# Late choice of PSUM banks, a norm weight applied to expert rows, and other small moves in an eight-core transformer layer

**Profile.** How to read it: one execution, slowest core, us unless ns; L and a number is a source line. 1 busy time by engine, 2 the same in 40 slices (tenths; PEclk the granted TensorE clock), 3 DMA queues, 4 the chain that set the end, 5 groups by cost and what they waited for, 6 DMA issues and landing times.

```text
span 4573.3 us, 87528 instructions; the slowest of 8 cores (4473.6 to 4573.3 us)
## 1 busy us (share of the span) xinstructions
PE 3561.5 (78%) x36192; PEld 2097.5 (46%) x36224; DVE 2331.3 (51%) x4499; ACT 1808.9 (40%) x3195; POOL 491.5 (11%) x487
## 2 busy tenths in 40 slices
PE   2778778786887877788878789776688898886887
PEld 1344344453455443455545445444455555553333
DVE  3655565454656555556545455543222222226998
ACT  3454345252545433355534244422122322223554
POOL 0000000010100001000001010011000000005774
PEclk9888888797998888799989798856899999998999
DMA  7698896363446445255536345333689978757986
GB/s 211 154 190 192 198 193 123 94 141 99 101 86 139 103 105 134 90 96 99 125 98 146 97 80 88 106 104 118 177 224 237 250 209 219 223 166 236 263 261 203
DMA packets 496171, 706.27 MB, mean 154 GB/s; under 512 B 224416, under 2 KB 342560, under 8 KB 483232
## 3 DMA queue, kind: packets, MB, share of 16 engines
q1 hardware_dynamic: 382192, 527.73, 39.5%
q0 software_dynamic: 113584, 172.88, 21.8%
HBM read 547.17 MB, written 309.42 MB: 187 GB/s over the span
## 4 chain that ended last, share of the span: by engine, by line
PE 58%; DVE 17%; DMA 8%; ACT 7%; issue 6%; POOL 1%; another core or an unknown queue 1%; SPq 1%; DVEq 0%; POOLq 0%; ACTq 0%
PE psA L480 55%; DVE arena L508 8%; DVE arena L516 6%; ACT arena L495 6%; PE psA L483 3%; DMA arena<-nam 3%; DVE arena L505 2%; DMA y_d<-arena 1%; ACT arena L502 1%; DMA arena<-wq 1%; DMA arena<-x 1%; POOL arena L508 1%; DMA arena<-y_d 1%; DVE arena L512 1%
## 5 line engine op out<-in xcount | busy, mean ns | idle before, releaser
L480 PE MATMUL psA<-arena 128*128 128x512 bf16 (+16 forms) x33504 | 3328.6, 279 | 751.8 <-DVE arena L508 318.5
L480 PEld LDWEIGHTS psA<-arena 128*64 128x64 bf16 (+3 forms) x33504 | 1882.1, 121 | 2091.2 <-issue 1487.1
L495 ACT ACTIVATE arena<-psA 128x256 f32<-128x256 f32 (+7 forms) x1392 | 941.8, 700 | 1220.3 <-PE psA L480 1133.6
L495 ACT ACTIVATE arena<-arena 128x1024 bf16<-128x1024 f32 (+7 forms) x968 | 565.9, 593 | 643.5 <-DVE arena L516 360.5
L508 DVE TENSOR_TENSOR arena<-arena 128x1024 bf16<-128x1024 bf16 (+11 forms) x1144 | 632.1, 565 | 256.7 <-ACT arena L495 181.6
L508 DVE TENSOR_TENSOR arena<-psA,arena 128x256 bf16<-128x256 f32 (+2 forms) x704 | 350.0, 497 | 586.3 <-ACT arena L495 548.1
L502 ACT CAST arena<-psA 128x512 bf16<-128x512 f32 x512 | 296.8, 586 | 794.0 <-PE psA L480 757.3
L516 DVE SCALAR_TENSOR_TENSOR arena<-psA,arena 128x512 f32<-128x512 f32 (+1 forms) x448 | 304.0, 679 | 369.9 <-PE psA L480 350.4
L483 PE MATMUL psA<-arena 128*128 128x128 bf16 (+1 forms) x2688 | 273.3, 253 | 245.6 <-DVE arena L512 89.5
L505 DVE CAST arena<-psA 128x512 bf16<-128x512 f32 x256 | 176.9, 691 | 486.8 <-PE psA L480 468.1
L516 DVE SCALAR_TENSOR_TENSOR arena<-arena 128x512 f32<-128x512 bf16 (+4 forms) x384 | 351.0, 916 | 142.6 <-ACT arena L495 116.7
(11 more groups left out here) (20 smaller groups left out, 288.7 us busy)
## 6 DMA issues: line engine op xcount, KB each, us to landing
arena<-x SPq DMA_DIRECT2D x128, 512.0 KB, 4.1
yr_d<-arena SPq DMA_DIRECT2D x192, 256.0 KB, 4.0
wg_b<-w_eg POOLq DMA_DIRECT2D x32, 1024.0 KB
wu_b<-w_eu POOLq DMA_DIRECT2D x32, 1024.0 KB
wd_b<-w_ed POOLq DMA_DIRECT2D x32, 1024.0 KB
x_d<-arena SPq DMA_DIRECT2D x64, 512.0 KB, 4.5
arena<-wg_b SPq DMA_DIRECT2D x32, 1024.0 KB, 6.2
arena<-wu_b SPq DMA_DIRECT2D x32, 1024.0 KB, 6.9
```

Of the source, the lines that this page charges most:

```text
L480: return lambda e: e.matmul(o, lhsT=l, rhs=rr, start=st, stop=sp, skip_group_check=True)
L495: nd = node("act", [lambda e: e.activation(out=o, in_=i, func=func, **kw)], r, w, c_act(n))
```

**Old kernel.**

- time, median of 3 runs: 4615.3 us (4610.4 to 4636.0)
- the profiled execution's own time: 4576.2 us
- its span on the slowest core: 4573.3 us
- spans of the 8 cores: 4473.6 to 4573.3 us
- busy, of the span: PE 78%, DVE 51%, ACT 40%, POOL 11%
- chain that ended last: PE 58%, DVE 17%, DMA 8%, ACT 7%, issue 6%

**Computes.**

```python
h = rms_norm(x, g_attn)
q, k, v = split(einsum('bsd,de->bse', h, w_qkv))
qa = rms_norm(q[:, :8], q_norm_na) * scale          # and ka, with k_norm_na
out_a = neighbourhood_attention(qa, ka, v[:, :8], rpb_na)   # 8 x 16 window, softmax(qk + bias)
qb = rope(rms_norm(q[:, 8:], q_norm_dil), pos) * scale      # and kb
out_b = mixture of dilated windows ((128, 1), (512, 4), (2048, 16)), weighted by softmax of their lse
x = x + concat(rms_norm(out_a, g_out_na), rms_norm(out_b, g_out_dil)) @ w_o
# hierarchical MoE on hf = rms_norm(x, g_ffn): top-1 group of 4, then top-2 of its 8 experts
a = silu(hf @ w_gate[e]) * (hf @ w_up[e])            # D 1024 -> 512
y = y + gates[:, e:e + 1] * (a @ w_down[e])
x = x + y
gate = sigmoid(rms_norm(x, g_ple) @ w_ple_gate)
return x + gate * (p_l @ w_ple_proj)                 # p_l: 256 wide
```

**Patch.**

- `gbank` returns a `Bank` without a number and a `Late` view. `schedule` gives it a physical bank when the node that opens it is chosen, the one that is free first; the instruction is built from `now(...)` afterwards. The durations that `schedule` assumes are also altered.
- The norm weight `g_ffn` is no longer multiplied on each token (a DVE operation with a broadcast row); the per-token scale goes to ACT, and 8 tensor-scalars multiply the transposed rows of each expert.
- The bias table holds -1e30 where masked, so the load of a mask table and the multiply by it go.
- The reciprocal root of the q and k statistics is spread over partitions by one matmul for each block of 512 where there were two: high and low halves lie in different rows of one bf16 tile.
- Two sets of shape registers, set ahead; `expert` is cut in an upper and a lower half with keys of their own; `yE` is a ring of 8.
- Keys move: projections of pair 0 of a sequence are spread like the others, norm tiles come a pair earlier, and the last sequence's `wo_chunk(c)` goes among the attention of its last pair.
- Expert weights and `p` come in another layout from the host; `p` arrives transposed, so that its transposes and copies go from the last part, and the copy of the transposed rows there goes from DVE to ACT.
- `x_ring` grows from 3 to 4, `xt_ring` from 1 to 2, `p_ring` shrinks from 6 to 5.

```diff
+class Bank:
+
+
+    def __init__(self, pool):
+        self.pool = pool
+        self.phys = None
+        self.users = []
+        self.left = 0
+        self.free = 0.0
+
+class Late:
+
+
+    def __init__(self, bank, aps, steps=()):
+        self.bank = bank
+        self.aps = aps
+        self.steps = steps
+
+    def __getitem__(self, key):
+        return Late(self.bank, self.aps, self.steps + (lambda a: a[key],))
+
+    def bitcast(self, dt):
+        return Late(self.bank, self.aps, self.steps + (lambda a: a.bitcast(dt),))
+
+    def rearrange(self, pat, **kw):
+        return Late(self.bank, self.aps, self.steps + (lambda a: a.rearrange(pat, **kw),))
+
+    def now(self):
+        a = self.aps[self.bank.phys]
+        for f in self.steps:
+            a = f(a)
+        return a
+
+def now(a):
+    return a.now() if isinstance(a, Late) else a
+
...
+        for b in list(reads) + list(writes):
+            if b.vb is not None and b.vb not in n.vbs:
+                n.vbs.append(b.vb)
+                if not b.vb.users:
+                    assert n.opens is None and eng == "pe"
+                    n.opens = b.vb
+                b.vb.users.append(n)
...
+        def bank_for(n):
+            best = None
+            k = 0
+            for q in n.opens.pool:
+                v = held.get(q)
+                if v is not None and v.left:
+                    continue
+                k += 1
+                t = 0.0 if v is None else v.free + 90.0
+                if best is None or t < best[0]:
+                    best = (t, q)
+            if best is None or (k < 2 and n.idx != opener[first]):
+                return None
+            return best
+
...
+        def pick_pe():
+            f = free["pe"]
+            while wait["pe"] and wait["pe"][0][0] <= f:
+                r, i = heap_pop(wait["pe"])
+                ready_pe.append(i)
+                ready_pe.sort()
+            best = None
+            for i in ready_pe:
+                n = nodes[i]
+                t = max(f, n.ready)
+                if n.opens is not None:
+                    q = bank_for(n)
+                    if q is None:
+                        continue
+                    t = max(t, q[0])
+                if t <= f:
+                    return (f, i)
+                if best is None or t < best[0]:
+                    best = (t, i)
+            while wait["pe"] and (best is None or wait["pe"][0][0] < best[0]):
+                r, i = heap_pop(wait["pe"])
...
+            if k == "pe":
+                ready_pe.remove(i)
+                n = nodes[i]
+                n.ready = max(n.ready, t)
+                if n.opens is not None:
+                    _, q = bank_for(n)
+                    v = held.get(q)
+                    if v is not None:
+                        for u in v.users:
+                            if u not in n.deps:
+                                n.deps.append(u)
+                                u.succ.append(n)
+                    held[q] = n.opens
+                    n.opens.phys = q
+                    opened.add(i)
+                    while first < len(opener) and opener[first] in opened:
+                        first += 1
+            elif avail[k]:
                 i = heap_pop(avail[k])
...
-                dma_free[k] = max(dma_free[k], free[k] + 1000.0) + n.nbytes / (220.0 if k == "sp" else 140.0)
+                dma_free[k] = max(dma_free[k], free[k] + 1000.0) + n.nbytes / (300.0 if k == "sp" else 140.0)
-                lat = 60.0 if (s.eng != k or k != "pe") else 0.0
+                lat = 90.0 if (s.eng != k or k != "pe") else 0.0
...
-    x_ring = ar.ring(3, [D], F32, "x")
+    x_ring = ar.ring(4, [D], F32, "x")
-    xt_ring = ar.ring(1, [4, 128], F32, "xT")
+    xt_ring = ar.ring(2, [4, 128], F32, "xT")
...
+    vbanks = []
+
     def gbank():
-        b = gset[0][gp[0] % len(gset[0])]
-        gp[0] += 1
-        return bank[b], bB[b]
+        v = Bank(gset[0])
+        vbanks.append(v)
+        b = Buf("g")
+        b.vb = v
+        return Late(v, bank), b
...
-            stm, bM = x_ring.next()
-            dma("sp", stm[:, 0:n], nam[:, o:o + n], [], [bM], n * 512)
-            act(stg[:, 0:n], stg[:, 0:n], AF.Exp, [bS], [bS], n)
             e, be = h_ring.next()
-            tt(e[:, 0:n], stg[:, 0:n], stm[:, 0:n], MUL, [bS, bM], [be], n)
+            act(e[:, 0:n], stg[:, 0:n], AF.Exp, [bS], [be], n)
             dma("sp", eb_d[h, :, o:o + n], e[:, 0:n], [be], [bEbd[h]], n * 256)
 
...
-        dma("pool", dst[e].rearrange("p (k f) -> p k f", k=kk), src[e].rearrange("(k p) f -> p k f", p=128), [], [bWcast[e][m]], 2500000, after=pace[0])
+        dma("pool", dst[e], src[e], [], [bWcast[e][m]], 2500000, after=pace[0])
...
-        tt(rb[:, 1, :], rs, rb[:, 0, :], SUB, [brs, brb_], [brb_], 512)
+        stt(rb[:, 1, :], rb[:, 0, :], gv[:, 30:31], rs, MUL, ADD, [brs, brb_, bGv], [brb_], 512)
         for i, (t, part, rw, br, sq, bsq) in enumerate(blocks):
             bc, bbc_ = gbank()
             bbc = [bbc_]
-            node("pe", [MM(bc, sel[:, i, :], rb[:, q, :], q == 0, q == 1) for q in range(2)], [brb_, bSel], bbc, 440.0)
+            node("pe", [MM(bc, sel[:, i, :], rb[:, 1, :], True, True)], [brb_, bSel], bbc, 220.0)
             sl = slice(512 * t, 512 * t + 512)
...
-            stt(h, xt, s2[:, 2:3], gf, MUL, MUL, [bx, bs2, bGf], [bh], 1024)
+            act(h, xt, AF.Identity, [bx, bs2], [bh], 1024, scale=s2[:, 2:3])
...
         if J:
-            at(J - 1 + (-0.12 if pos else 0.3), lambda J=J: load_w(J))
-            at(J - 1 + (-0.1 if pos else 0.3), lambda J=J: load_eb(J))
+            at(J - 1.27, lambda J=J: load_w(J))
+            at(J - 1.1, lambda J=J: load_eb(J))
             for t in range(4):
-                at((J - 1 + 0.25 * t) if pos else (J - 0.5 + 0.125 * t), lambda J=J, t=t: proj(J, t))
+                at(J - 1.15 + 0.25 * t, lambda J=J, t=t: proj(J, t))
         if pos == 0 and s:
             for c in range(16):
-                at(J - 0.99 + c / 32.0, lambda s=s, c=c: norm_tile(s, c))
+                at(J - 2 + 0.25 * (c // 4) + 0.06 * (c % 4) + 0.02, lambda s=s, c=c: norm_tile(s, c))
         for c in range(4):
             f = attn_na if pos % 2 == 0 else attn_dil
             for hu in range(2):
                 at(J + 0.25 * c + 0.01 + 0.125 * hu, lambda J=J, c=c, f=f, hu=hu: f(J, c, hu))
         if pos == 7:
             for c in range(4):
-                at((J + 1.3 + 0.8 * c) if s + 1 < nseq else (J + 1.0 + 0.1 * c), lambda s=s, c=c: wo_chunk(s, c))
+                at((J + 1.3 + 0.8 * c) if s + 1 < nseq else (J + 0.3 + 0.25 * c), lambda s=s, c=c: wo_chunk(s, c))
     NCAST = 32
     for i in range(NCAST * 3):
         at(0.6 + i * (NJ - 2.0) / (NCAST * 3), lambda i=i: cast_w(NE - NCAST + i // 3, i % 3))
 
...
-    yE = [ar.alloc([D], BF16, 2, f"yE{i}") for i in range(6)]
+    yE = ar.ring(8, [D], BF16, "yE")
...
     use_table("silu_and_others")
-    pregs = [nc.tensor.alloc_register(f"rn{i}") for i in range(4)]
-    shp = [nc.tensor.shape_register(i) for i in range(4)]
+    pregs = [nc.tensor.alloc_register(f"rn{i}") for i in range(NTL - 2)]
+    shps = [[nc.tensor.shape_register((NTL - 2) * q + i) for i in range(NTL - 2)] for q in range(2)]
...
         h, bh = hE.next()
         node("sp", [lambda en: en.dma_start_transpose(out=h, in_=reg_d[CAP * e:CAP * e + CAP, :])], list(bReg) + Zb, [bh], 100.0, nbytes=2900000, emb=False)
+        for k in range(8):
+            ts(h[:, k, :], h[:, k, :], gv[:, 8 + k:9 + k], None, MUL, None, [bh, bGv], [bh], CAP, 0.26)
         hcur[e] = (h, bh)
...
         def setreg(en):
-            en.reg_load(pregs, regs_i[0:1, e, :])
+            en.reg_load(pregs, regs_i[0:1, e, 0:NTL - 2])
             return en.move_shape(shp, [[(1, r)] for r in pregs])
-        bShape = bSh
-        node("pe", [setreg], [bRegs], [bShape], 900.0)
+        shp = shps[e % 2]
+        bShape = bSh[e % 2]
+        at(e - 0.6, lambda: node("pe", [setreg], [bRegs], [bShape], 700.0))
+        at(e, lambda: expert_up(e, wg, bwg, wu, bwu, h, bh, aT, ba, shp, bShape))
+        at(e + 0.5, lambda: expert_down(e, wd, bwd, aT, ba, shp, bShape))
+
+    def expert_up(e, wg, bwg, wu, bwu, h, bh, aT, ba, shp, bShape):
...
+    def expert_down(e, wd, bwd, aT, ba, shp, bShape):
+        for m in range(NTL):
+            yt, by = yE.next()
             for hf in range(2):
                 g, bg = gbank()
                 fns = []
                 for f in range(4):
-                    o, rr = g, wd[:, f, 512 * hf:512 * hf + 512]
-                    if m >= 3:
-                        o, rr = o.shape_from_register(shp[m - 2]), rr.shape_from_register(shp[m - 2])
-                    fns.append(MM(o, aT[:, f, 128 * m:128 * m + 128], rr, f == 0, f == 3))
-                node("pe", fns, [bwd, bShape] + ba, [bg], 870.0 if m < 4 else 300.0)
+                    rr = wd[:, f, 512 * hf:512 * hf + 512]
+                    if m < 3:
```

(132 more changed lines are left out.)

79 lines of the change are left out of this document (38 added, 41 removed).

**Forecast.** TensorE was taken to bound most of the kernel, though idle about a fifth of each stage. The terms summed to 351 us, taken as some 310 for overlap and possible clock loss, giving 4305 us, range 4150 to 4440.

**Outcome.** Change in run time: -11.6%.

| | before | after |
|---|---|---|
| time, median of 3 runs | 4615.3 us | 4158.5 us (4095.6 to 4304.9) |
| the profiled execution's own span | 4573.3 us | 4094.1 us |
| busy, PE / DVE / ACT / POOL | 3561.5 / 2331.3 / 1808.9 / 491.5 us | 3305.0 / 2216.0 / 1905.0 / 436.7 us |

In two of the three runs of the kernel after, the cores of one die had a lower granted clock and took some per cent longer, so the ratio is taken from undisturbed runs of both kernels: 0.8836, 95% interval 0.8745 to 0.8927. Of 4615.3 us that is 4078 us, a gain of 537 us, where 310 us were forecast. By the spans in the profiles the gain is 479 us on the slowest core and 513 us by the median of the cores (4529 to 4016).

The account below looks back on a forecast made before the run.

Parts of the forecast that it names:

- banks, 70 us: Attention: waits for VectorE's tensor-tensors, 318 us over the run, shrink by perhaps 70 us as banks are taken when free.
- less idle time would cost clock: Across stages: removed idle time may cost granted clock, 0.85 in attention; one reason to take 310 us, not 351.
- Output projection of the last sequence among attention, 80 us: Stage behind attention: three of four chunks, about 260 us alone, overlap the last pair's attention, saving an estimated 80 us.
- Experts, 35 us: Expert stage: TensorE idles 97 of 460 us; the next expert's work fills the wait for the last product, minus 35 us.
- Start, 50 us for the masks: Start: mask loads are 53 us of the chain's first 230 us, with more later; 50 us taken as saved.
- Half of the spread matmuls, 71 us: Attention: 256 fewer matmuls of 512 columns, at the 279 ns mean, take 71 us of TensorE off the chain.
- Last part, 45 us: Last part: 128 copies leave VectorE, the fullest engine, 73 us at 567 ns; TensorE, 280 us busy, lets 45 through.

**Why the prediction was right in direction and too small.**

The forecast was a gain of some 310 us, to 4305 us and not below 4150, with 0.93 for faster. The kernel gained 537 us (ratio 0.8836, 0.8745 to 0.8927) and took 4078 us.

**What caused the gain.** The main cause is that a shared PSUM bank is now picked when the order of TensorE is made, and no longer in turn when the work is recorded. Alone on the kernel before, this gave 7.4% (343 of 4615 us), more than half of the whole change's 11.6% (537 us). Put back to turns in the kernel after, with all else of the change kept, it left a gain of only 3.7%. By the spans of the profiled executions (median of the cores) it is worth 348 us one way and 314 the other, of 513. The second cause is the second set of shape registers: with a single set the expert stage took 877 us again, as before (875), where after has 798.

**The step that failed: banks, 70 us.** The forecast gave the late choice of banks perhaps 70 us, a share of the 318 us in which matmuls waited for VectorE's tensor-tensors. Those waits did shrink by about that much: by 49 us, to 270, with late banks alone, and by 85 us, to 234, in the whole change. But late banks alone were worth 343 us, so the waits for one operation were the wrong measure. Three banks in turn did not merely make some matmuls late, they fixed the order. By the program's text, a chunk of the output projection takes bank after bank in short steps with a VectorE or ScalarE step between them, and holds one of them over several; and the projections of the next pair of heads, recorded behind it, wait for their turn. Between 1104 and 1126 us the kernel before had no matmul but the chunk's, with about 1 us of idle time ahead of most of its pieces. So nearly all of the gain in attention lies where that projection runs. Of pairs 8 to 28, which fell from 2014 to 1704 us (median of the cores), the three stretches with it took 548, 546 and 540 us and then 434, 435 and 436; the two without it took 197 and 195, then 200 and 202. The Trainium skill, "PSUM — Partial Sum Buffer", section "Engine vs sequencer instructions", says that matmuls start and complete in program order. The runs fit that: in pairs 16 to 20 matmuls waited 29.5 us for VectorE's scalar-tensor-tensors with banks in turn and 13.1 us with late banks, where only the order of the same instructions and their banks differ.

**The part that was left out: the clock.** The forecast feared that less idle time would cost clock. It was the other way. With banks in turn and all else as after, TensorE was busy for 3427 us on the slowest core; with late banks and the same operations, 3305 us. Of the 265 us between these two spans 122 us are thus busy time and 143 us idle time. Between the kernel before and the kernel before with late banks alone it is 156 us of busy time and 173 us idle. Most of this busy time is clock: by the trace's record of the granted clock, TensorE was busy at its lower level (1.2 GHz) for 750 us with banks in turn and 540 with late ones, and for 839 us in the kernel before and 517 with late banks alone. One batch of 28 matmuls (16 of the router, 12 of the projection) took 8.57 us in a stretch at 0.50 and 4.60 us in one at 0.94; at that proportion the clock makes, as an estimate, 97 of the 122 us and 150 of the 156. From before to after, the granted clock in pairs 16 to 20 went from 0.85 to 0.89, and in the output projection and routing of the last sequence from 0.62 to 0.74. The Trainium skill, "TensorE: Matmul & The Clock Gate", section "A second HAM failure mode: psum-queue depth-cycling", describes a kernel that cycles through PSUM banks at 512 columns, idles shortly between groups, and has its clock fall and rise for it. The two pairs of kernels here agree: 0.872 in turn against 0.889 late (slowest cores), and 0.877 against 0.909 (medians of the cores).

**The other terms.**
- Output projection of the last sequence among attention, 80 us: measured 84 us (475 to 391, from the end of pair 28 to the first expert write). Right in size, but not by the move of the keys. Late banks with the old keys gave 67 us of it (408). Everything else in the change, the move among it, gave 17 us on top of that, and 16 us with banks in turn (459). The keys were not tried by themselves.
- Experts, 35 us: measured 77 us, and by another way than stated. The next expert was to fill the wait for the last product; that wait stayed, 70.9 us before and 69.7 after. What went were the waits for ScalarE's copies of the short products (27.2 us), time with no releaser at the load of the shapes (26.3 us), and 29 us of TensorE's busy time. With a single set of registers all three came back (27.9, 20.5 and 37 us): with two, the next expert's matmuls lie between the short products.
- Start, 50 us for the masks: pairs 0 to 7 became 16 us shorter (727 to 712), and what the masks gave of that is not shown. With the masks gone and banks in turn these pairs took 742 us, longer than before; with the masks kept and late banks 718. The mask loads were 23% of the first 230 us of the chain; with them gone the table loads are 20%, so the wait passed in part to the transfers behind them.
- Half of the spread matmuls, 71 us: not settled. Put back, they added 61 us of work to TensorE (busy time weighted by the granted clock, medians of the cores), but the whole was 5 us longer: the clock was higher, 0.907 against 0.894, and the idle time fell by 42 us. The ratios to before, 0.903 and 0.884, have overlapping intervals. In the two stretches without an output projection they cost 13 us together.
- Last part, 45 us: measured 14 us (430 to 416). The forecast had 128 copies at 567 ns, 73 us, come off VectorE; they were 61.5 us (64 of 1024 columns at 687 ns and 62 of 256 at 283 ns in the trace), and VectorE lost 50 us of work in the stage (374.6 to 324.6). It had been on the chain for some 180 of 437 us and then was for some 60 of 417. In its place came the writes of `out` (23%, 96 us) and ScalarE, which took over 64 copies at 1.00 us; TensorE's transposes then waited 67.5 us for ScalarE, 36.5 before. The term took the relief of the fullest engine to reach the time down to TensorE's busy time, and left out the writes.

The rings (one more tile of x, one more transposed tile) are worth 41 us by the spans, in an interval that also holds nothing. With the durations of before, from which the order is made, the whole took 2 us more, but pairs 0 to 7 took 27 us less and the experts 18 us more. What remains in pairs 8 to 28, 106 us with banks in turn against before, was not taken apart: rings, per-token scale on ScalarE, keys, and matmuls are all in it. Host layouts were not tried by themselves either.

**What to carry to other kernels.**

When a buffer is handed out in turn before the order is known, the turn can become the order: look for stretches in the timeline where one task's short steps have the engine to themselves. Do not size them by the waits for one engine alone; here the waits named were 318 us in all, the gain was 343 us, and about half of it was busy time, most of that a higher granted clock. Where instructions read state that is loaded ahead of them (here shape registers), one set kept two experts apart and cost 79 us; a second set let them overlap. Before sizing work taken off the fullest engine, look at what else stands on the chain of that stage: in the last part 50 us off VectorE gave 14.

**What the runs showed of the hardware that was not expected.**

- The same operations in another order and in other banks changed TensorE's busy time by 122 us of 3427; its busy time at the lower level of the granted clock fell from 750 to 540 us.
- The expert weights and `p` in a layout with long rows cut the packets of the software queue from 113,584 to 27,824 for the same 172.9 MB, and the issue of a gate or up weight transfer on POOL from 852 to 515 ns. The time of those packets, as a share of 16 engines' span, was 21.8% of 4573 us and 21.3% of 4094 us, so it fell by about an eighth while the packets became a quarter.
- 256 tensor-scalars on 128x768 were added to the experts (VectorE 226.8 to 303.4 us busy there). TensorE waited 4.8 us for them in two places of the stage, and once more ahead of the first expert: its rows landed at 2840.9 us, its eight tensor-scalars ran to 2844.5, and its first matmul started at 2844.7, so they stood in the way for some 4 us.
